# Hybrid decoder layer on eight cores: the group mean, the norm weight and the state add of the SSD steps

## The edit

ScalarE's squares of a group (128x512) are added up by GpSimd to 128x128 in two additions, and the mean is one matmul in place of four. ScalarE multiplies y by the norm weight in place, four activations of 128x128, and VectorE's output is one multiplication of 128x512 in place of four of 128x128. In VectorE's program the state add stands ahead of the copy of the unit.

```diff
 # TensorE
         def mean(s):
-            pe.wait_ge(aq.h, aq.of("sq", g, s))
+            pe.wait_ge(po.h, po.of("fold", g, s))
             if s:
                 pe.wait_ge(aq.h, aq.of("ln", "rst", g, s - 1))
-            for b in range(4):
-                o = pe.matmul(ps[:, 1, 0:128], c512[:, :], m["sq0"][:, b * 128:(b + 1) * 128], start=(b == 0), stop=(b == 3))
-            o.then_inc(sx.h, sx.ev("mean", g, s))
+            pe.matmul(ps[:, 1, 0:128], c512[:, :], m["sq0"][:, 0:128]).then_inc(sx.h, sx.ev("mean", g, s))
 # ScalarE, sq(s)
-            a.activation(m["sq0"][:, :], m["ysA%d" % (s % 2)][:, :], AF.Square).then_inc(aq.h, aq.ev("sq", g, s))
+            y = m["ysA%d" % (s % 2)]
+            a.activation(m["sq0"][:, :], y[:, :], AF.Square).then_inc(aq.h, aq.ev("sq", g, s))
+            a.wait_ge(aq.h, aq.n)
+            for b in range(4):
+                f = 4 * (s % 4) + b
+                a.activation(y[:, b * 128:(b + 1) * 128], y[:, b * 128:(b + 1) * 128], AF.Identity, scale=snw[:, f:f + 1]
+                             ).then_inc(aq.h, aq.ev("ysn", g, s))
 # VectorE, out(s)
-            for b in range(4):
-                f = 4 * q + b
-                o = v.scalar_tensor_tensor(mix[g][:, 16 + f, 2 + 128 * i:130 + 128 * i],
-                                           m["ysA%d" % (s % 2)][:, b * 128:(b + 1) * 128], snw[:, f:f + 1],
-                                           m["rst%d" % (s % 2)][:, :], MUL, MUL)
-            o.then_inc(dq.h, dq.ev("yout", g, s))
+            v.tensor_tensor(mix[g][:, 16 + 4 * q:20 + 4 * q, 2 + 128 * i:130 + 128 * i],
+                            m["ysA%d" % (s % 2)][:, :].rearrange("p (b t) -> p b t", t=128),
+                            mk(m["rst%d" % (s % 2)][:, :], [(0, 4), (1, 128)]), MUL).then_inc(dq.h, dq.ev("yout", g, s))
 # VectorE, the loop
             if 1 <= s <= nstep:
                 diagonal(s - 1)
+            if 1 <= s <= nstep:
+                state(s - 1)
             if s < 16:
                 vraw(i, q)
-            if 1 <= s <= nstep:
-                state(s - 1)
 # GpSimd
-        for s in range(nstep + 1):
+        def fold(s):
+            q = m["sq0"]
+            pl.wait_ge(aq.h, aq.of("sq", g, s))
+            pl.tensor_tensor(q[:, 0:256], q[:, 0:256], q[:, 256:512], ADD).then_inc(po.h, po.ev())
+            pl.wait_ge(po.h, po.n)
+            pl.tensor_tensor(q[:, 0:128], q[:, 0:128], q[:, 128:256], ADD).then_inc(po.h, po.ev("fold", g, s))
+
+        for s in range(nstep + 2):
             if s % 4 == 0 and 4 <= s <= 16:
                 pool_load(pl, 2)
             if s < nstep:
                 decayed(s)
             if 1 <= s <= 16:
                 gated(s - 1)
+            if 2 <= s <= 17:
+                fold(s - 2)
```

## What the kernel has to compute

```python
y = y + d_skip.astype(f32)[:, None] * xs
y = y.reshape(bsz, L, SSM_WIDTH) * jax.nn.silu(z.astype(f32))
yg = y.reshape(bsz, L, SSM_GROUPS, SSM_WIDTH // SSM_GROUPS)     # 4 groups of 512 channels
yg = yg * lax.rsqrt(jnp.mean(yg * yg, axis=-1, keepdims=True) + EPS)
y = yg.reshape(bsz, L, SSM_WIDTH) * norm_w.astype(f32)
```

## Baseline

| what | us |
|---|---|
| time before, median of 3 runs (lowest to highest) | 2827.75 (2599.28 to 2870.58) |
| time of the profiled execution | 2616.99 |
| span of the profile, slowest core (all cores 2591.2 to 2615.4) | 2615.4 |
| TensorE busy | 2324.5 (89%) |
| VectorE busy | 1329.5 (51%) |
| ScalarE busy | 887.0 (34%) |
| GpSimd busy | 659.2 (25%) |

### Its profile

One profiled execution on the slowest core, in us unless ns is written; L12 is line 12 of the kernel. 1 busy time (PEld: TensorE's weight loads), 2 busy tenths in 40 slices (PEclk: granted clock), 3 DMA queues, 4 the chain that ended last, 5 costly groups with the idle time before them and its releaser, 6 DMA issues.

```text
span 2615.4 us, 44770 instructions; the slowest of 8 cores (2591.2 to 2615.4 us)
## 1 busy us (share of the span) xinstructions
PE 2324.5 (89%) x15905; PEld 1485.0 (57%) x15905; DVE 1329.5 (51%) x2867; ACT 887.0 (34%) x1528; POOL 659.2 (25%) x718
## 2 busy tenths in 40 slices
PE   3888999979998899965679999889999999999995
PEld 1467787557445565543346754334445777776773
DVE  3657334774236826764442146556202787884003
ACT  2666543542225524542221133333112333332111
POOL 0336522540003714532340012110110121220003
PEclk7999898999999999987889999999999999999998
DMA  9676685336985863358985889999898999997966
GB/s 207 115 148 115 109 156 89 66 62 138 193 153 130 186 128 64 66 141 204 228 217 106 170 142 179 186 175 167 165 153 147 156 182 165 176 176 135 196 119 108
DMA packets 85033, 386.71 MB, mean 148 GB/s; under 512 B 9552, under 2 KB 18000, under 8 KB 56912
## 3 DMA queue, kind: packets, MB, share of 16 engines
q0 software_dynamic: 39888, 268.58, 62.0%
q1 hardware_dynamic: 44928, 115.27, 15.4%
HBM read 609.32 MB, written 43.07 MB: 249 GB/s over the span
## 4 chain that ended last, share of the span: by engine, by line
PE 67%; DMA 11%; DVE 9%; issue 6%; ACT 3%; POOL 2%; POOLq 1%; SPq 0%; DVEq 0%; ACTq 0%
PE psum L889 22%; PE psum L913 12%; PE psum L834 10%; PE psum L468 7%; PE psum L551 5%; DMA t_xr<-xrb 3%; PE psum L598 3%; DMA o_sst_s<-t_sj 3%; DMA t_sj<-sstT 3%; PE psum L774 2%; DMA t_wslot<-w_up 1%; DVE t_caccb L1541 1%; DMA t_xst<-xl 1%; DVE t_mix L1743 1%; DVE t_cacc L1541 1%
## 5 line engine op out<-in xcount | busy, mean ns | idle before, releaser
L889 PE MATMUL psum<-t_h,t_wslot 128*128 128x512 bf16 (+2 forms) x4224 | 695.5, 326 | 15.8 <-DMA t_wslot<-w_up 13.9
L889 PEld LDWEIGHTS psum<-t_h,t_wslot 128*128 128x128 bf16 x4224 | 409.2, 97 | 302.2 <-issue 27.6
L1391 ACT ACTIVATE t_fa<-psum,t_cpk 128x510 f32<-128x510 f32 (+2 forms) x264 | 177.2, 672 | 454.2 <-PE psum L889 346.0
L913 PE MATMUL psum<-t_actT,t_wslot 128*128 128x321 bf16 (+1 forms) x1936 | 322.0, 328 | 3.7 <-DMA t_wslot<-w_down 2.0
L913 PEld LDWEIGHTS psum<-t_actT,t_wslot 128*128 128x128 bf16 x1936 | 188.3, 97 | 137.3 <-issue 4.9
L834 PE MATMUL psum<-t_mix,t_wslot 128*128 128x321 bf16 (+1 forms) x1536 | 259.0, 332 | 5.0 <-ACT t_accw L1348 3.1
L1945 DVE SCALAR_TENSOR_TENSOR t_fa<-psum,t_cpk,t_fa 128x510 f32<-128x510 f32 (+2 forms) x264 | 151.0, 572 | 186.3 <-ACT t_fa L1391 186.3
L834 PEld LDWEIGHTS psum<-t_mix,t_wslot 128*128 128x128 bf16 x1536 | 151.7, 99 | 110.7 <-issue 7.7
L1997 DVE TENSOR_TENSOR t_accf<-t_accf,t_sqf 128x510 f32<-128x510 f32 (+2 forms) x32 | 23.2, 726 | 318.5 <-ACT t_sqf L1417 318.5
L2113 POOL TENSOR_TENSOR t_cacc<-t_cacc,t_caccb 128x512 f32<-128x512 f32 (+2 forms) x88 | 116.6, 1326 | 238.1 <-DVE t_caccb L1541 142.4
L2103 POOL DMA_DIRECT2D t_wslot<-w_up x88 | 48.2, 548 | 472.0 <-PE psum L889 412.6
(11 more groups left out here) (305 smaller groups left out, 3520.9 us busy)
## 6 DMA issues: line engine op xcount, KB each, us to landing
t_wslot<-w_up POOLq DMA_DIRECT2D x88, 1024.0 KB, 14.2
t_wslot<-w_in POOLq DMA_DIRECT2D x76, 1024.0 KB, 10.3
t_wslot<-w_down POOLq DMA_DIRECT2D x64, 704.0 KB, 8.6
t_wslot<-w_out POOLq DMA_DIRECT2D x32, 1024.0 KB, 12.7
t_wslot<-w_v POOLq DMA_DIRECT2D x16, 1024.0 KB, 10.4
t_sj<-sstT SPq DMA_DIRECT2D x32, 512.0 KB, 8.1
o_sst_s<-t_sj SPq DMA_DIRECT2D x32, 512.0 KB, 8.6
t_xst<-xl SPq DMA_DIRECT2D x16, 512.0 KB, 14.7
```

Source lines behind the costliest of these rows:

```text
L889: o = pe.matmul(bk[:, 0:n], W[:, kk * 128:(kk + 1) * 128], h[:, k, c0:c0 + n], start=(k == 0), stop=(k == 15))
L913: o = pe.matmul(bk[ck][:, 0:n], W[:, k * 128:(k + 1) * 128], actT[g][:, kk, c0:c0 + n], start=(kk == 0), stop=(kk == 43))
L1391: a.activation(fa[q][z][:, o0:o0 + w], pb("fconv", g, c, z, ck)[:, 2:2 + w], AF.Identity, bias=fcw[:, ch, 3:4], scale=fcw[:, ch, 2:3]).the ...
```

## Measured

The kernel now needs 6.8% more time.

The changed kernel takes 2777.32 us (median of 6 runs), the kernel before 2602.38 us (6 runs); the ratio is 1.068, 95% interval 1.0663 to 1.0697. It is slower by 6.8%. The median of the first three runs before, 2827.75 us, came from executions in which some cores ran at a lower clock; the ratios leave such executions out.

The account below looks back on a forecast made before the run. TensorE bounds the SSD steps, but the fold behind the gating closes a ring of 11.0 us a step: about 85 us over seven tiles' worth, some 10 us for the clock, from 2599.28 us to about 2690 us, range 2650 to 2735.

Parts of the forecast that it names:

- The predicted loop: SSD steps: TensorE stands still at mean(s-2) until GpSimd has done gated(s-1) and the fold; engines run one ring per step.
- the length of the loop: One SSD step around all engines: 11.0 us forecast, so a tile takes 48.8 us against 36.7, 12 us more.
- TensorE's part: In each SSD step: 1.05 us from the transposes to the first exponent's input, plus 0.3 us for the mean.
- some 10 us: Whole kernel: time added if TensorE's larger gaps lower its granted clock.
- first exponential to the end of the gating: In each SSD step: 8.03 us from the profile, plus about 0.5 us more for ScalarE's multiplications, net.
- fold, hand-overs, to the next mean: GpSimd in each SSD step: additions at half and a quarter of 1.12 us with two hand-overs, an estimated 1.1 us.
- ScalarE's multiplications: In each SSD step: four at 0.31 us each, less the slack and VectorE's shorter output, about 0.5 us more.
- The tile's fifth unit and preparation: Per tile, beyond its four steps: 3.6 us for the fifth unit and 1.2 us for the preparation.
- The strongest counter-case: VectorE's shorter queue lets GpSimd fold in time: about 2580 us; chances given: within 2% 0.08, faster by over 2% 0.02.
- What TensorE was to gain from a mean of one matmul: SSD steps: about 0.8 us a step leaves TensorE, 25 us over 32 steps.

## Looking back

### Why the kernel became slower, and where the prediction missed

**The main cause is where the fold stands in GpSimd's program.** The fold is the two additions of the squares that the mean's matmul now needs; the gating is GpSimd's addition and multiplication that give a step's y, which is squared one pass later; the front is TensorE's work that opens a step. GpSimd adds up the squares of step s-2 only behind the gating of step s-1, and that gating needs the front of step s. TensorE waits for the fold ahead of its front of step s+1. So each front waits for a way round all four engines that began with the front before. Before the change the mean asked for ScalarE's squares, and no wait of TensorE for them shows in the profile. In the first SSD stage TensorE waited 75.7 us for the fold, and a step there takes 13.66 us, against about 7 us before where TensorE was not held. With the fold moved ahead of the gating, and nothing else changed, the ratio to the kernel before falls from 1.068 to 1.0102; with the fold alone added to the kernel before it is 1.0619.

**The predicted loop was right, in kind and in place.** I forecast that TensorE would stand still ahead of the mean until GpSimd had gated and folded, and slower by over 2%. Both came. The time did not: 2690 us, with a range up to 2735, against 2777.

**The step that failed is the length of the loop: 11.0 us a step forecast, 13.66 measured.** Over the 28 steps, seven tiles' worth, that the forecast counted this is about 74 us of the 87 that it lacked. Two terms of the loop were mis-sized: TensorE's part, taken at the full clock, with "some 10 us" for the clock in the whole kernel (1.6 us of the 2.66 a step); and the work added to ScalarE and GpSimd (most of the other 1.06). By segment, with a pass of the changed kernel in which twelve matmuls that nothing reads were added ahead of TensorE's wait in the last column:

| segment of a pass | forecast, us | changed kernel | with TensorE kept busy, at full clock |
|---|---|---|---|
| mean, then the front up to the first exponential | 1.35 | 2.63 | 1.49 |
| first exponential to the end of the gating | 8.53 | 9.51 | 8.89 |
| fold, hand-overs, to the next mean | 1.1 | 1.52 | 1.68 |
| sum | 11.0 | 13.66 | 12.06 |

- *The clock.* Of the 2.66 us that were missing in a step, 1.6 (13.66 less 12.06) go with TensorE's clock at 1.2 GHz. I took TensorE's durations from rows at the full clock, though the forecast itself had TensorE stop for several microseconds in every pass; the granted clock of the stage fell from 0.94 to 0.79. TensorE's front lies in the loop, so what it lengthens is paid in full. The twelve added matmuls in each pass brought back 0.9%, about 24 us, with a clock of 0.86. Of the 28 passes six began and ended at the full clock and took 11.92 to 12.18 us; those inside a tile that began and ended at the lower took 13.28 to 14.16 us. No run had all passes at the full clock, so the clock's share over all steps stays an estimate, 1.6 us times 28 steps, about 45 us.
- *ScalarE's multiplications.* I gave them 0.5 us net. From the squares' start to the logarithm it was 0.52 us before (513.89 to 514.41), now 1.91 us (566.26 to 568.17), as the multiplications first wait for the squares to end; VectorE's shorter output gives back 0.43 us (1.12 less 0.69). That is 0.96 us net. With the fold alone in the kernel, so without the multiplications and with the old output and state add, a step took about 12.75 us in place of 13.66, and the kernel 0.6% less.
- *The fold.* At half and a quarter of 1.12 us with hand-overs I had 1.1 us. The additions took 0.72 and 0.45 us, and it is 1.52 us with the hand-overs.
- *The tile's fifth unit and preparation.* Forecast 4.8 us beyond four steps. A tile opens with a fifth unit of 16 matmuls of another projection; two such units lie 60.88 us apart (589.46 to 650.34), 6.2 us more than four steps of 13.66, again at the lower clock (5.96 us for a unit of 3.6). Over seven tiles that is another 10 us.

**The strongest counter-case did not come about.** It was that VectorE's shorter queue would let GpSimd reach the fold in time. The output takes 0.69 us and VectorE's work is shorter by 22 us in all, but VectorE waits for ScalarE's reciprocal root (1.76 us in a pass of 13.66), so GpSimd's gating is no earlier. In the first SSD stage of the kernel before, it ended 3.1 to 5.3 us after TensorE came to the mean; with the whole change but the fold it ended 2.2 to 5.0 us after. In no step was it in time.

**What TensorE was to gain from a mean of one matmul, 25 us in the forecast, does not show even when the loop is open.** With the fold ahead of the gating, TensorE has the single matmul and the kernel is still 1.0% slower than before, with 7.4 us of waits for the fold left in the first stage; with the old mean and everything else of the change it is 0.7% slower. The intervals of the two overlap, so the shorter mean buys nothing that shows.

### What to carry to other kernels

When an operation moves to another engine, ask what already stands ahead of it in that engine's program, and follow that back: if it needs the step that the waiting engine has yet to start, or started last, the pipeline closes to one step at a time. The remedy is only an order: put what others wait for ahead of what only your own next step needs. And size a loop in which TensorE stops every time with TensorE's durations at the lower clock, not with those of a timeline in which it never stopped.

### What the runs showed of the hardware

- Added TensorE work that nothing uses made the kernel faster, ratio 1.0587 against 1.068, with a higher granted clock (0.86 against 0.79 in the first SSD stage). A single fp32 matmul of 128 columns took 0.77 us at the lower clock and 0.46 us at the full.
- GpSimd's additions do not shrink in proportion: 1.27 us for 512 columns, 0.72 for 256, 0.45 for 128; the three lie on a line with about 0.2 us at no columns, an estimate from these rows. The Trainium skill, "GPSIMD Engine Reference", section "3.1 Elementwise — side-by-side cycle accounting", gives a two-input addition as 1.96 times slower there than on VectorE, at 2048 elements; at 512 the runs here show 1.27 us against 0.68 us for VectorE's state add, 1.9 times, which agrees (VectorE's addition reads one input from PSUM). GpSimd's multiplication of the same size took 1.12 us.
- ScalarE's four in-place multiplications of 128x128 took 1.28 us together, more than VectorE's four fused operations of the same size (1.12 us) into which the weight had been folded, and VectorE then still needed 0.69 us.
